# A 32-byte shift of the split input in on-chip memory, and zero products with another stationary operand

**Trace summary.** The page is one execution under the profiler, slowest core; times in us unless marked ns, Lnnn a source line. Parts: engine busy times, 40 slices in busy tenths (PEclk is TensorE's granted clock), DMA queues, the critical chain, the costliest instruction groups (busy, mean ns, idle before and its releaser), DMA issues.

```text
span 1549.4 us, 26920 instructions
## 1 busy us (share of the span) xinstructions
PE 1435.0 (93%) x10545; PEld 1166.4 (75%) x10560; DVE 906.0 (58%) x1607; ACT 577.1 (37%) x916; POOL 4.3 (0%) x10
## 2 busy tenths in 40 slices
PE   9999999989978999999999999997878999998876
PEld 7999998988978897999998999432316989542223
DVE  6898877784435576888877986410005997411002
ACT  4543455522445654444445144321105235321101
POOL 0000000000000000000000000000000000000000
PEclk9999999899999999999998999999999999999998
DMA  8999854412532344888873749999997849999995
GB/s 302 397 357 311 300 203 137 164 55 69 179 121 96 123 151 163 324 305 306 302 282 133 261 150 398 343 409 409 409 409 278 309 139 346 355 410 409 409 409 234
DMA packets 115851, 420.87 MB, mean 272 GB/s; under 512 B 12960, under 2 KB 13104, under 8 KB 115616
## 3 DMA queue, kind: packets, MB, share of 16 engines
q1 hardware_dynamic: 114624, 414.19, 71.9%
q0 software_dynamic: 1120, 5.20, 0.9%
HBM read 416.71 MB, written 2.62 MB: 271 GB/s over the span
## 4 chain that ended last, share of the span: by engine, by line
PE 68%; DMA 9%; SPq 9%; DVE 6%; ACT 4%; issue 4%; DVEq 0%; ACTq 0%
PE work L947 26%; PE acc L947 12%; SPq L765 8%; PE work L982 7%; PE work L1038 4%; PE work L1589 3%; DMA over_splits<-wstream_d 3%; PE work L907 2%; DMA c_act<-wstream_d 2%; PE work L917 2%; ACT whi L1679 1%; DMA raw<-wstream_d 1%; DMA tables<-wstream_d 1%; DMA over_vpad<-wstream_d 1%; DVE wlo L2133 1%
## 5 line engine op out<-in xcount | busy, mean ns | idle before, releaser
L2133 DVE TENSOR_TENSOR wlo<-raw,whi 128x1024 fp32r<-128x1024 f32 x264 | 320.6, 1222 | 160.9 <-ACT whi L1679 160.5
L1679 ACT ACTIVATE whi<-raw 128x1024 fp32r<-128x1024 f32 x264 | 276.9, 1056 | 275.6 <-PE work L947 187.1
L947 PE MATMUL work<-hhi,whi 128*128 128x256 f32 x1024 | 293.0, 286 | 2.3 <-DVE hlo L2161 1.3
L947 PE MATMUL work<-hhi,wlo 128*128 128x256 f32 x1024 | 291.1, 284 | 0.0
L947 PE MATMUL work<-hlo,whi 128*128 128x256 f32 x1024 | 291.1, 284 | 0.0
L947 PEld LDWEIGHTS work<-hhi,whi 128*128 128x128 f32 x1024 | 197.8, 193 | 4.9 <-DVE wlo L2133 2.5
L947 PEld LDWEIGHTS work<-hlo,whi 128*128 128x128 f32 x1024 | 197.8, 193 | 0.2
L947 PEld LDWEIGHTS work<-hhi,wlo 128*128 128x128 f32 x1024 | 197.7, 193 | 0.0
L2904 DVE TENSOR_TENSOR pair_b<-work,pair_a 128x256 f32<-128x256 f32 x16 | 6.8, 424 | 205.0 <-ACT pair_a L2086 205.0
L2244 DVE SCALAR_TENSOR_TENSOR ada_tiles<-ada_tiles,c_act 128x1024 f32<-128x1024 f32 x96 | 116.2, 1219 | 2.1 <-DMA ada_tiles<-ada_d 2.1
L982 PE MATMUL work<-hf,raw 128*128 128x256 f32 x512 | 111.5, 379 | 0.0
(11 more groups left out here) (502 smaller groups left out, 2671.2 us busy)
## 6 DMA issues: line engine op xcount, KB each, us to landing
raw<-wstream_d SPq DMA_DIRECT2D x364, 512.0 KB, 4.8
ada_tiles<-ada_d SPq DMA_DIRECT2D x96, 512.0 KB, 5.2
over_splits<-wstream_d SPq DMA_DIRECT2D x80, 512.0 KB, 15.1
over_select<-wstream_d SPq DMA_DIRECT2D x48, 512.0 KB, 14.8
tables<-wstream_d SPq DMA_DIRECT2D x34, 512.0 KB, 15.1
over_end<-wstream_d SPq DMA_DIRECT2D x24, 512.0 KB, 14.6
spare_d<-wstream_d SPq DMA_DIRECT2D x20, 512.0 KB, 14.5
over_pool<-wstream_d SPq DMA_DIRECT2D x20, 512.0 KB, 15.1
```

Of the source, the lines that this page charges most:

```text
L947: mm = pe.matmul(out, a, b, start=(start and k == 0), stop=(stop and k == n - 1), skip_group_check=skip)
L1679: act.activation(whi[n % AHEAD][:], tiles[SLOT[SPLITS[n]]][:], ACT.Copy).then_inc(s("hi_done"), 1)
L2133: dve.tensor_tensor(wlo[n % AHEAD][:], tiles[SLOT[SPLITS[n]]][:], whi[n % AHEAD][:].bitcast(F32), ALU.subtract).then_inc(s("lo_done"), 1)
```

**Old kernel.**

| what | value |
|---|---|
| median of 3 runs | 1553.62 us |
| profiled execution: span | 1549.4 us |
| TensorE matmul busy | 1435.0 us (93%), 10545 matmuls |
| VectorE / ScalarE busy | 906.0 us (58%) / 577.1 us (37%) |
| chain that ended last | PE 68%, DMA 9%, SPq 9%, DVE 6%, ACT 4% |
| largest steps of the chain | PE work L947 26%, PE acc L947 12%, SPq L765 8%, PE work L982 7%, PE work L1038 4% |
| mixer's fill products with `hhi` or `hlo` moving (L1038) | 3 x 288, 295, 290 and 288 ns |
| products with the zero tile | 92 of 380 ns (median) on L917, 14 on L1096 |
| DMA, 0 to 200 us / 1000 to 1120 us | 333 / 409 GB/s |

**Reference program.**

```python
def swiglu(x, w_gate, w_up, w_down):
    return (jax.nn.silu(x @ w_gate) * (x @ w_up)) @ w_down
...
h = swiglu(rms_norm(x, ffn1_pre_norm[l]), ffn1_w_gate[l], ffn1_w_up[l], ffn1_w_down[l])
...
gates = jax.nn.sigmoid(u @ w_branch_gate[l]).reshape(b, s, N_BRANCH, d)
...
proj = h @ w_in[l]
...
x = x + g1[:, None, :] * (mixed @ w_out[l])
```

**Patch.** A tensor of 8 f32 per partition (32 bytes), which nothing uses, is made ahead of `hhi`; so `hhi`, `hlo` and `tables` behind them lie 32 bytes further on. The zero tile shrinks from 128 to 112 bf16 per partition (256 to 224 bytes), so that all that comes behind it lies where it lay. As 112 columns are too few for a 128-column stationary operand, the zero products now take the memory of the ones, read as bf16, as stationary; their moving operand is still a zero, so that their result is zero.

```diff
         hf = sb("hf", [P, DC, T])
+        sb("apart", [P, 8])
         hhi = sb("hhi", [P, DC, T], F32R)
         hlo = sb("hlo", [P, DC, T], F32R)
         tables = sb("tables", [P, NCONST + 3 * T + NPARAM])
...
-        zero = sb("zero", [P, P], BF16)
+        zero = sb("zero", [P, 112], BF16)
...
         ones = sb("ones", [P, P])[:, :]
+        ones16 = ones.bitcast(BF16)[:, 0:P]
...
                 for _ in range(n):
-                    pe.matmul(work[bank][:, :], zero[:, :], spread(zero[:, 0:1], (512,), (0,)), start=True, stop=True)
+                    pe.matmul(work[bank][:, :], ones16, spread(zero[:, 0:1], (512,), (0,)), start=True, stop=True)
...
                 for out in banks:
-                    pe.matmul(out, zero[:, :], spread(zero[:, 0:1], (512,), (0,)), start=True, stop=True)
+                    pe.matmul(out, ones16, spread(zero[:, 0:1], (512,), (0,)), start=True, stop=True)
```

**After the run.** The kernel now needs 1.3% less time.

The changed kernel took 1534.26 us (median of 4 runs, 1528.8 to 1538.87), the kernel before 1555.38 us on the same chip (4 runs, 1553.19 to 1557.34): a ratio of 0.9868, 95% interval 0.984 to 0.9895. That is faster by 1.3%, 2.7 us under the lower end of the predicted range. The profiled executions are 22.3 us apart (span 1549.4 and 1527.1 us).

A forecast was written before the change was run, and what follows sets the result against it. TensorE, 93% busy, was taken to bound the kernel where the change acts. 12.0 us from line 947 and perhaps half of the mixer's 2.9 made about 13, counted as 10 for waits: 1543.5 us, range 1537 to 1554.

The forecast's parts named there:

- The mechanism: Products with `hhi` or `hlo` moving: 32 bytes off the weights' residue they step like `yp`, 116.7 instead of 120.0 ns.
- What it took as speaking against the rule: `memhi`, at 96 bytes past a multiple of 128 with a listed 282 ns, the only evidence against the offset as cause.
- The sum: Line 947: 3648 products at 3.3 ns give 12.0 us; the mixer's 864 up to 2.9 us; about 13 us at most.
- The allowance for waits: Part lost where weight streaming or tile splitting on ScalarE and VectorE ends the wait: about 13 us counted as 10.
- the mixer's fill products: In the mixer, 864 products give up to 2.9 us, of which perhaps half lies on the path.
- The rival that the prediction named: Weight tiles landing in moved `tables` arrive later: 34 tiles, 0.12 us more each, 1558 us; slower by over 0.3% at 0.08.

**Why the prediction was right in its cause and too small in its size.**

**The main cause.** The time fell because products with the input (`hhi`, `hlo`) as moving operand follow each other faster when the input's place, modulo 128 bytes, is not that of the stationary weights (`whi`, `wlo`). Shifting the input (and `tables`) alone by 32 bytes brought 1535.5 us against 1556.6, the ratio 0.9847; shifting the weights and the input together brought nothing (0.9998), nor did `tables` alone (1.0003) or the ones as stationary operand alone (0.9986). The step, from the start of one product to the start of the next, was 120.0 ns before, 117 ns with the shift and 119.8 ns when the weights followed. Of the 21 us between the medians of the changed kernel and the one before, these steps are some 10; another operand's shorter step and the clock, below, make up the rest.

**The mechanism was read rightly.** The prediction compared the steps of two moving operands, 120.0 ns for `hhi` at the residue of the weights (the same start modulo 128 bytes) and 116.7 ns for `yp`, the input of the pool products, at 32 bytes from it, and said that `hhi` would get `yp`'s speed. It came to 117.0. What it took as speaking against the rule, `memhi` (the mixer's memory input) at 96 bytes with a listed 282 ns, is no contradiction: a distance of 96 is a slow one too, and when the weights moved by 32 bytes, so that `memhi` was 64 away, its step went from 120.0 to 117.8 ns.

**The step that failed first: a term was missing.** The sum held only products that read what moved: 3648 products at 3.3 ns, 12.0 us, and up to 2.9 us in the mixer. The products with `ahi` or `alo` moving, the down products of the SwiGLUs, were left at 118 ns, since `ahi` stays put. They went to 113.5 ns and took 4.4 us less in all (123.8 to 119.4 us for 1050 steps). They stand between the products with `hhi`. In four of the five traces in which `hhi` was not 32 bytes from the weights, `ahi` was at 118 ns in every tile; in the fifth, with only `tables` moved, one tile of 44 was at 113.3 ns. In the three traces in which it was 32 bytes away, `ahi` was at 113.5 ns in nearly all tiles of the changed kernel, both times, and in one of the two SwiGLUs with the shift alone. It is thus a pattern of steps that an execution falls into; it can be reached without the shift, but was held over many tiles only with the 32-byte shift. What tips it over was not tried, and the cause stays open.

**The allowance for waits was wrong where it was made.** The prediction cut 13 us to 10, for waits for weights and their splitting. In the SwiGLUs nothing was lost: the lead over the kernel before grew by 4.9 us from 31 us to the end of the first and by 5.5 us from the mixer's end to the end of the second, as much as the steps give (1056 products at 3.0 ns and 528 at 4.4 ns in each, 5.5 us). In the mixer's fill products, of which half had been counted, the steps gave next to nothing: the lead grew by 4.4 us from 217.6 to 541.6 us, of which 384 products at 3 ns are 1.2 us and the clock (0.92 against 0.96 in 80 us, 3.2 us) the rest.

**The last part goes with the clock, which the prediction left out, and some of it came with the change.** Of 22.3 us between the profiled executions, some 14 are steps on the path (4.9 and 5.5 us in the SwiGLUs, 1.2 between the first of them and the mixer, 2 to 3 in the two layers, which have 960 such products), and 1.3 were there at 31 us; about 7 go with stretches in which TensorE was granted 1.2 instead of 2.4 GHz, of which the execution before had more. Not all of that is chance. From 218 to 400 us of the kernel before, the lead over its trace, by the starts of the same products, grew by 5.4 us in the changed kernel, 4.9 when it ran again, 5.3 with the shift alone and 4.9 with the shift by 64 bytes, but by 0.1 with the ones alone, 1.0 with weights and input together and 0.3 with `tables` alone. The steps give some 1.2 us of it. The granted clock sorts the traces in the same way. First before and with weights and input together, then the changed kernel and the shift alone (window, its length, TensorE busy in us and its number of products, granted clock as a share of 2.4 GHz, DMA share, GB/s):

```profile
235.00:256.00 21.00, 19.90 (x120) 0.92 0.44 150
325.00:345.00 20.00, 15.83 (x112) 0.83 0.23 77
235.00:256.00 21.00, 19.89 (x128) 0.92 0.52 175
325.00:345.00 20.00, 16.48 (x128) 0.91 0.16 53
```

```profile
235.00:256.00 21.00, 20.59 (x163) 1.00 0.50 168
325.00:345.00 20.00, 16.55 (x144) 1.00 0.08 27
235.00:256.00 21.00, 20.59 (x156) 1.00 0.53 176
325.00:345.00 20.00, 16.35 (x140) 1.00 0.07 27
```

Both windows hold a stretch of half clock in all four traces in which `hhi` has its slow step, and in none of the four in which `hhi` was moved away from the weights. Why a faster step should leave them out is not shown. Elsewhere the stretches differ from execution to execution: the four runs of the changed kernel had a mean granted clock of 0.965 to 0.973 and 1534.3 us, the same kernel in a second series 0.958 to 0.966 and 1538.8 us (17.8 us less than before by the medians, 15.7 us by the ratio of 0.9899). The shift alone took 1535.5 us at 0.962 to 0.966, so the gain does not need the higher clock. That the second series lies inside the predicted range (1537 to 1554 us) is scatter between series; 1543.5 us was too cautious in all three.

**The rival that the prediction named**, weight tiles landing later in the moved `tables`, did not come: with `tables` alone shifted the kernel took 1553.8 against 1555.7 us.

**What two rules would have made of the time.** The Trainium skill, "SBUF — State Buffer", section "Who interferes with whom", gives TensorE two independent read ports, one for the moving operand and one for loading weights, and lets only the port shared by VectorE and GpSimd cause contention. By that rule the place of the two operands would not matter and the time would have stayed at 1556 us. The traces differ: 120.0 against 117 ns for a distance alone, and the measurement decides. The Trainium skill, "TensorE: Matmul & The Clock Gate", section "Wait — 56ns, not 53.3ns?", has back-to-back matmuls start the number of columns at 2.4 GHz plus about 2.5 ns apart, an estimate of 109 ns for 256 columns. In its section "Back-to-back issue gap" the Trainium skill keeps this for matmuls by themselves, and in a stream of weight loads and matmuls it lets both set the spacing. The traces agree with the second: no held step on the split weights came down to 109 ns, the shortest was 113.3 ns.

That weight loads and moving reads collide in memory is the natural reading of these runs, but it was argued only; the runs show the dependence on the distance, not the place of the collision.

**What to carry to other kernels.**

Where every matmul has a weight load beside it, compare the distances of starts by moving operand at a full clock, and look up where each operand begins relative to the stationary one, modulo 128 bytes: power-of-two tile sizes put them on the same residue by themselves, and 32 unused bytes took 18 to 21 us of 1556 off here. Allow for it that products beside the changed ones can change speed too, and test such a gain with a kernel in which both operands move together, which must give it back.

**What was not expected of the hardware.**

The step of a product of 256 columns in fp32r, at a full clock, by the distance of the moving operand from the stationary one modulo 128 bytes, over all traces (the mixer's short fill stretches left out):

| distance | step, ns | seen in |
|---|---|---|
| 0 | 120.0, 119.9 | `hhi` before; `yp` with the weights moved |
| 32 | 117.0, 116.7, 116.7; at times 117.8 | `hhi` after, `yp` before, `ohi` with the weights moved; `hhi` and `yp` in layer 1 after |
| 32 | 118.0 | `ahi` with the weights moved |
| 64 | 118 or 113.5 | `ahi`, `ohi`, `hhi` shifted by 64; `memhi` with the weights moved only 118 |
| 96 | 120.0 | `memhi` before |

At 64 bytes there are two steps 4.4 ns apart, held for tens of microseconds: `ahi` changed from 118.0 to 113.5 ns within one execution of the changed kernel, between its fourth and fifth tile. At 32 bytes the step is not single either: in the changed kernel `yp` had 116.7 ns in layer 0 and 117.8 ns in layer 1, and one tile of `hhi` (48 products from 32 us on) went at 119.9 ns. So the distance sets the usual step, not each one. With only `tables` shifted, `ohi`'s median was 114 ns, though nothing that its products read had moved, so the shorter step also depends on something beside the two operands.
